# The down projection of a SwiGLU block: twelve token tiles taken in pairs, with seven block products a pair in place of eight

### What does this kernel compute?

```python
def rmsnorm(x, g):
    xf = x.astype(jnp.float32)
    y = xf * lax.rsqrt(jnp.mean(xf * xf, axis=-1, keepdims=True) + EPS)
    return (y * g.astype(jnp.float32)).astype(x.dtype)

def swiglu(h, w_gate, w_up, w_down):
    return (jax.nn.silu(h @ w_gate) * (h @ w_up)) @ w_down
...
        h2 = rmsnorm(x, norm_ffn_g[l])
        x = x + swiglu(h2, w_ffn_gate[l], w_ffn_up[l], w_ffn_down[l])
    return rmsnorm(x, norm_final_g)
```

### What does the change do?

Tiles 0 to 3 (and tile 16 on the even cores) keep the plain products, 22 matmuls for each half. Tiles 4 to 15 go in six pairs after them. A pair, two halves of the 2816 channels and two halves of the output columns make a 2 x 2 block product, and it is computed with seven block products of 11 matmuls. Its weight sums T1, T2, T4 and T3 (each 11 x 512 values a partition; T3 is written over a weight slab) are made once on VectorE between the plain tiles; its activation sums (four of 11 x 128 values a partition and pair) on GpSimd, into two sets of buffers. Three PSUM banks serve a pair; temporaries are copied or added from PSUM by ScalarE and VectorE between products, and three of the four output blocks need two additions on VectorE. The final scaling is one VectorE instruction for each half of a tile, with no part on GpSimd or ScalarE; the special end for the last tile goes. The residual is loaded into other buffers, two weight slabs go to other ring slots and are loaded earlier, and the scratch for dynamic DMA descriptors is 4096 in place of 8192.

```diff
-FD_SLOTS = {"fd00": "wo0", "fd01": "ga0", "fd02": "wab0", "fd10": "ga1", "fd11": "wab1", "fd12": "gb1"}
+FD_SLOTS = {"fd00": "wo0", "fd01": "ga0", "fd02": "wab0", "fd10": "ga1", "fd11": "gb0", "fd12": "wo1"}
...
+    def down_layout(self):
...
+        self.plain = [0, 1, 2, 3] + [n for n in range(16, self.NT)]
+        self.pairs = [(n, n + 1) for n in range(4, 16, 2)]
+        self.actr = m["arena"][:, 0:21 * TOK].rearrange("p (j t) -> p j t", t=TOK)
...
+        for k, (n1, n2) in enumerate(self.pairs):
+            self.xof[n1], self.xof[n2] = ((5, 6), (7, 8), (2, 3))[k % 3]
+        self.xwas = {}
...
+                    "S4": eleven(m["xs"][:, 0:1408])}]
+        self.dT = {nm: m["hT"][:, 5632 * i:5632 * (i + 1)].rearrange("p (c t) -> p c t", t=512) for i, nm in enumerate(("T1", "T2", "T4"))}
+        self.junk = [m["junk"][:, 512 * i:512 * (i + 1)] for i in range(2)]
+        self.squares = [(n, hf) for hf in range(2) for n in self.plain]
...
+    def fd(self, hf, a, z):
+        v = self.mem["ring"][self.slot[f"fd{hf}{a // 8}"]]
+        return v[:, a % 8 * 512:(a % 8 + z - a) * 512].rearrange("p (c t) -> p c t", t=512)
...
+    def sp_dout(self, E, n):
+        _, _, r0, w = self.TILES[n]
+        k = self.xof[n]
+        for hf in range(2):
+            E.wait_ge(self.s("dfin"), (n, hf))
+            for a, z in row_cuts(w):
+                E.e.dma_start(out=self.mem["out"][r0 + a:r0 + z, hf * 512:(hf + 1) * 512].rearrange("r (q t) -> r q t", t=256),
+                              in_=self.xh(n, hf)[a:z]).then_inc(self.s(f"do{k}").up(n, 16), 16)
...
+    def dve_down(self, E, n, hf):
+        CH, key = self.TILES[n][3], ("DN", n, hf)
+        v = self.xh(n, hf)
+        E.wait_ge(self.s(f"dx{self.xof[n]}"), n)
         E.wait_ge(self.full(key), key)
-        E.e.tensor_tensor(out=v, in0=self.ps(key)[0:CH, 0:w], in1=v, op=ALU.add).then_inc(self.evac(key).h, 1)
+        E.e.tensor_tensor(out=v, in0=self.psq(key, CH), in1=v, op=ALU.add).then_inc(self.evac(key).h, 1)
...
+    def dve_dT1(self, E):
+        T = self.dT["T1"]
+        for x in range(3):
+            for g in range(2):
+                self.pdone(E, 10, x, g)
+        self.w_wait(E, "fd00")
+        self.w_wait(E, "fd10")
+        E.e.tensor_tensor(out=T[:, 0:8, :], in0=self.fd(1, 0, 8), in1=self.fd(0, 0, 8), op=ALU.subtract).then_inc(self.s("dT").up("1a"), 1)
+    def dve_dT1b(self, E):
+        T = self.dT["T1"]
+        self.w_wait(E, "fd01")
+        self.w_wait(E, "fd11")
+        E.e.tensor_tensor(out=T[:, 8:11, :], in0=self.fd(1, 8, 11), in1=self.fd(0, 8, 11), op=ALU.subtract).then_inc(self.s("dT").up("1"), 1)
+    def dve_dT2(self, E):
+        T, T1 = self.dT["T2"], self.dT["T1"]
+        E.wait_ge(self.s("dT"), "1")
+        self.w_wait(E, "fd12")
+        E.e.tensor_tensor(out=T[:, 0:5, :], in0=self.fd(1, 11, 16), in1=T1[:, 0:5, :], op=ALU.subtract).then_inc(self.s("dT").up("2a"), 1)
+        E.e.tensor_tensor(out=T[:, 5:11, :], in0=self.fd(1, 16, 22), in1=T1[:, 5:11, :], op=ALU.subtract).then_inc(self.s("dT").up("2"), 1)
+    def dve_dT4(self, E):
+        T, T2 = self.dT["T4"], self.dT["T2"]
+        E.wait_ge(self.s("dT"), "2")
+        self.w_wait(E, "fd02")
+        E.e.tensor_tensor(out=T[:, 0:5, :], in0=self.fd(0, 11, 16), in1=T2[:, 0:5, :], op=ALU.subtract).then_inc(self.s("dT").up("4a"), 1)
+        E.e.tensor_tensor(out=T[:, 5:11, :], in0=self.fd(0, 16, 22), in1=T2[:, 5:11, :], op=ALU.subtract).then_inc(self.s("dT").up("4"), 1)
+    def dve_dT3(self, E):
+        key = ("DN", self.plain[-1], 1)
+        E.wait_ge(self.full(key), key)
+        E.wait_ge(self.s("dT"), "1")
+        for o, (a, z) in ((11, (0, 5)), (11, (5, 8)), (11, (8, 11))):
+            v = self.fd(1, a, z)
+            E.e.tensor_tensor(out=v, in0=self.fd(1, o + a, o + z), in1=v, op=ALU.subtract).then_inc(self.s("dT").up(f"3{a}"), 1)
+    def aq(self, n, h, a, z):
+        b, t, r0, CH = self.TILES[n]
+        if h == 1 and a == 10:
+            o = r0 - self.OFF[b]
+            return self.actv[21, b][:, o:o + CH].rearrange("p (c t) -> p c t", t=CH)
+        return self.actr[:, 11 * h + a:11 * h + z, r0:r0 + CH]
+    def pool_dS(self, E, k):
+        n1, n2 = self.pairs[k]
+        CH = self.TILES[n1][3]
+        S = {nm: v[:, :, 0:CH] for nm, v in self.dS[k % 2].items()}
+        if k == 0:
+            self.mul_done(E)
+            self.ffn_done(E)
+        elif k == 1:
+            for n in self.plain[0:2]:
+                E.wait_ge(self.s(f"do{self.xof[n]}"), n)
+        if k >= 2:
+            key = ("db", k - 2)
+            E.wait_ge(self.full(key), ("DP", k - 2, 4))
+        up = lambda i: self.s("dS").up((k, i))
+        E.e.tensor_tensor(out=S["S1"][:, 0:10, :], in0=self.aq(n2, 0, 0, 10), in1=self.aq(n2, 1, 0, 10), op=ALU.add).then_inc(up("1a"), 1)
+        E.e.tensor_tensor(out=S["S1"][:, 10:11, :], in0=self.aq(n2, 0, 10, 11), in1=self.aq(n2, 1, 10, 11), op=ALU.add).then_inc(up(1), 1)
+        E.wait_ge(self.s("dS"), (k, 1))
+        E.e.tensor_tensor(out=S["S2"], in0=S["S1"], in1=self.aq(n1, 0, 0, 11), op=ALU.subtract).then_inc(up(2), 1)
+        v = self.aq(n2, 0, 0, 11)
+        E.e.tensor_tensor(out=v, in0=self.aq(n1, 0, 0, 11), in1=v, op=ALU.subtract).then_inc(up(3), 1)
+        E.wait_ge(self.s("dS"), (k, 2))
+        E.e.tensor_tensor(out=S["S4"][:, 0:10, :], in0=self.aq(n1, 1, 0, 10), in1=S["S2"][:, 0:10, :], op=ALU.subtract).then_inc(up("4a"), 1)
+        E.e.tensor_tensor(out=S["S4"][:, 10:11, :], in0=self.aq(n1, 1, 10, 11), in1=S["S2"][:, 10:11, :], op=ALU.subtract).then_inc(up(4), 1)
+    DBANK = {1: "da", 2: "da", 6: "db", 7: "db", 4: "db", 5: "dc", 3: "dc"}
+    def pe_DP(self, E, k, r, bank=None):
+        n1, n2 = self.pairs[k]
+        CH = self.TILES[n1][3]
+        key = (self.DBANK[r], k)
+        S = self.dS[k % 2]
+        if k == 0:
+            self.mul_done(E)
+        if r in (3, 5, 6, 7):
+            E.wait_ge(self.s("dS"), (k, {5: 1, 6: 2, 7: 3, 3: 4}[r]))
+        if r in (4, 5, 6, 7):
+            E.wait_ge(self.s("dT"), {4: "4", 5: "1", 6: "2", 7: "38"}[r])
+        if r == 2:
+            E.wait_ge(self.s("ds1"), k)
+        elif r == 7:
+            E.wait_ge(self.s("du2"), k)
+        elif r == 3:
+            E.wait_ge(self.s("dt15"), k)
+        elif r == 4:
+            E.wait_ge(self.s("dc22"), k)
+        first = r in (1, 6, 5)
+        if first:
+            self.claim(E, key, bank)
+        for c in range(11):
+            if r in (1, 2, 4, 7):
+                n, h = {1: (n1, 0), 2: (n1, 1), 4: (n2, 1), 7: (n2, 0)}[r]
+                lhs = self.aq(n, h, c, c + 1)[:, 0, :]
+            else:
+                lhs = S[{5: "S1", 6: "S2", 3: "S4"}[r]][:, c, 0:CH]
+            if r in (4, 5, 6):
+                rhs = self.dT[{4: "T4", 5: "T1", 6: "T2"}[r]][:, c, :]
+            else:
+                hf, q = {1: (0, c), 2: (0, c + 11), 3: (1, c + 11), 7: (1, c)}[r]
+                rhs = self.fd(hf, q, q + 1)[:, 0, :]
+            i = E.e.matmul(self.ps(key)[0:CH, :], lhsT=lhs, rhs=rhs, start=(first and c == 0), stop=(c == 10), skip_group_check=True)
+        i.then_inc(self.full(key).up(("DP", k, r)), 1)
...
+    def act_ds1(self, E, k):
+        key, CH = ("da", k), self.TILES[self.pairs[k][0]][3]
+        self.dtemp_wait(E, k, "s1")
+        E.wait_ge(self.full(key), ("DP", k, 1))
+        E.e.activation(out=self.dtemp(k, "s1"), in_=self.psq(key, CH), func=AF.Copy).then_inc(self.s("ds1").up(k), 1)
+    def dve_du(self, E, k, nm):
+        bank, r = {"u2": ("db", 6), "t15": ("dc", 5)}[nm]
+        key, CH = (bank, k), self.TILES[self.pairs[k][0]][3]
+        self.dtemp_wait(E, k, nm)
+        E.wait_ge(self.s("ds1"), k)
+        E.wait_ge(self.full(key), ("DP", k, r))
+        E.e.tensor_tensor(out=self.dtemp(k, nm), in0=self.psq(key, CH), in1=self.dtemp(k, "s1"), op=ALU.add).then_inc(self.s("d" + nm).up(k), 1)
+    def dve_dC(self, E, k, w):
+        n1, n2 = self.pairs[k]
+        CH = self.TILES[n1][3]
+        n, hf = {"11": (n1, 0), "12": (n1, 1), "21": (n2, 0), "22": (n2, 1)}[w]
+        v = self.xh(n, hf)
+        E.wait_ge(self.s(f"dx{self.xof[n]}"), n)
+        if w == "11":
+            key = ("da", k)
+            E.wait_ge(self.full(key), ("DP", k, 2))
+            E.e.tensor_tensor(out=v, in0=self.psq(key, CH), in1=v, op=ALU.add).then_inc(self.s("dC11").up(k), 1)
+            return
+        bank, r, nm, dst, done = {"22": ("db", 7, "t15", "da", "dc22"), "12": ("dc", 3, "u2", "dc", "dc12"),
+                                  "21": ("db", 4, "s1", "db", "dc21")}[w]
+        key, to = (bank, k), (dst, k)
+        if w == "22":
+            E.wait_ge(self.s("dC11"), k)
+            E.wait_ge(self.s("dt15"), k)
+        elif w == "12":
+            E.wait_ge(self.s("du2"), k)
+        else:
+            E.wait_ge(self.s("dt15"), k)
+            E.wait_ge(self.s("du2"), k)
+        E.wait_ge(self.full(key), ("DP", k, r))
```

(281 more changed lines are left out.)

47 lines of the change are left out of this document (6 added, 41 removed).

### What does the profiler show before the change?

The page is one execution under the profiler, slowest core; times in us unless marked ns, Lnnn a source line. Parts: engine busy times, 40 slices in busy tenths (PEclk is TensorE's granted clock), DMA queues, the critical chain, the costliest instruction groups (busy, mean ns, idle before and its releaser), DMA issues.

```text
span 969.2 us, 18275 instructions; the slowest of 8 cores (960.7 to 969.2 us)
## 1 busy us (share of the span) xinstructions
PE 931.5 (96%) x5838; PEld 535.3 (55%) x5838; DVE 622.5 (64%) x1074; ACT 460.7 (48%) x880; POOL 169.3 (17%) x171
## 2 busy tenths in 40 slices
PE   4798999999999999999999989999999999999995
PEld 4464555555454565544445646666666665455444
DVE  5786688566777767544557888888888884111222
ACT  4896665666758484423534553333333332113443
POOL 2000000000000010310002638444444300421000
PEclk9898999999999999999999999999999999999998
DMA  9995215106000053304567334322322239400443
GB/s 203 222 223 150 81 60 100 31 3 129 1 2 1 1 95 81 88 29 125 161 164 147 121 76 71 54 51 42 49 45 44 45 71 232 128 1 22 166 160 115
DMA packets 36293, 87.00 MB, mean 90 GB/s; under 512 B 13504, under 2 KB 13504, under 8 KB 34272
## 3 DMA queue, kind: packets, MB, share of 16 engines
q0 software_dynamic: 7344, 33.03, 19.8%
q1 hardware_dynamic: 28728, 52.49, 17.6%
q10 hardware_dynamic: 120, 0.22, 0.1%
HBM read 100.02 MB, written 16.12 MB: 120 GB/s over the span
## 4 chain that ended last, share of the span: by engine, by line
PE 92%; DMA 2%; ACT 1%; issue 1%; SPq 0%; POOL 0%; DVE 0%; DVEq 0%; ACTq 0%; POOLq 0%
PE pf L480 28%; PE pf L1429 26%; PE pf L1589 15%; PE pf L488 9%; PE pf L1213 6%; PE pf L786 3%; PE pf L629 2%; DMA ring<-wall 2%; PE pf L394 1%; DMA ring<-xall 1%; PE pf L527 0%; PE pf L1065 0%; PE pf L732 0%; PE pf L1067 0%; PE pf L1022 0%
## 5 line engine op out<-in xcount | busy, mean ns | idle before, releaser
L480 PE MATMUL pf<-hT_sb,ring 128*128 128x512 bf16 (+1 forms) x1024 | 232.2, 373 | 0.0
L480 PEld LDWEIGHTS pf<-hT_sb,ring 128*128 128x128 bf16 x1024 | 98.8, 98 | 104.2 <-issue 1.7
L1589 PE MATMUL pf<-ring,arena_sb 128*128 128x512 bf16 (+2 forms) x726 | 152.2, 373 | 0.0
L1429 PE MATMUL pf<-hT_sb,ring 128*128 128x216 bf16 (+2 forms) x864 | 132.0, 302 | 3.7 <-DVE arena_sb L1479 3.7
L4700 POOL DMA_DIRECT2D ring<-wall x51 | 28.3, 558 | 538.7 <-PE pf L480 221.3
L1589 PEld LDWEIGHTS pf<-ring,arena_sb 128*128 128x128 bf16 (+1 forms) x726 | 76.2, 106 | 75.8
L1429 PEld LDWEIGHTS pf<-hT_sb,ring 128*128 128x128 bf16 x864 | 82.9, 98 | 41.3 <-issue 4.1
L1429 PE MATMUL pf<-ring 128*128 128x512 bf16 (+2 forms) x480 | 78.2, 302 | 2.4 <-ACT hT_sb L1309 1.3
L480 PE MATMUL pf<-arena_sb,ring 128*128 128x512 bf16 (+1 forms) x256 | 62.6, 371 | 0.0
L1213 PE MATMUL pf<-ring,arena_sb 128*128 128x512 bf16 (+1 forms) x256 | 60.0, 379 | 0.0
L1429 PEld LDWEIGHTS pf<-ring 128*128 128x128 bf16 x480 | 46.0, 98 | 23.4 <-issue 2.8
(11 more groups left out here) (221 smaller groups left out, 1555.0 us busy)
## 6 DMA issues: line engine op xcount, KB each, us to landing
ring<-wall POOLq DMA_DIRECT2D x15, 1024.0 KB, 12.0
ring<-xall SPq DMA_DIRECT2D x26, 512.0 KB, 6.3
ring<-wall POOLq DMA_DIRECT2D x26, 512.0 KB, 7.3
arena_sb<-xall SPq DMA_DIRECT2D x12, 512.0 KB
x1spill<-arena_sb SPq DMA_DIRECT2D x12, 512.0 KB
hT_sb<-x1spill SPq DMA_DIRECT2D x12, 256.0 KB, 10.5
ring<-x1spill SPq DMA_DIRECT2D x12, 256.0 KB
out<-ring SPq DMA_DIRECT2D x12, 256.0 KB, 2.2
```

What stands on the lines that cost most here:

```text
L480: i = E.e.matmul(v, lhsT=ring[:, o:o + 128], rhs=rhs[:, c, :], start=(c == 0), stop=(c == kc - 1))
L1429: i = E.e.matmul(v, lhsT=lhs[:, c * 128:(c + 1) * 128], rhs=rhs[:, c, :], start=(first and c == 0), stop=(c == 3), skip_group_check=True)
L1589: ins = E.e.matmul(self.ps(key)[0:CH, 0:w], lhsT=self.actv[c, b][:, o:o + CH], rhs=ring[:, z:z + w], start=(c == 0), stop=(c == 21))
```

### What were the times without the change?

| what | value |
|---|---|
| time, median of 3 runs | 971.63 us (970.57 to 971.65) |
| the profiled execution, its time | 970.8 us |
| its span, slowest core (core 7, an odd one) | 969.2 us |
| spans of the 8 cores | 960.7 to 969.2 us |
| TensorE matmul (PE) busy | 931.5 us, 96% |
| VectorE (DVE) busy | 622.5 us, 64% |
| ScalarE (ACT) busy | 460.7 us, 48% |
| GpSimd (POOL) busy | 169.3 us, 17% |
| chain of waits that ended last | PE 92%, DMA 2%, ACT 1%, issue 1% |
| down projection's matmuls (L1589) | 152.2 us, 15% of that chain |

### What did the forecast say?

TensorE was taken to bound the kernel, busy without a gap in the down projection. 971.6 - 14.0 (fewer matmuls) + 1.5 (late weight sums) + 2.0 (longer end) = 961.1 us; predicted 961, range 958 to 965.5, faster with 0.93.

### Did it help?

The edit hardly moved the run time (-0.39%).

The changed kernel takes 967.05 us, the kernel before beside it 971.1 us (medians of six executions each). Three of the twelve, two of the changed kernel and one of the kernel before, were slow by 5 to 19% (in those two the cores of one die ran at a lower clock); without them the medians are 966.64 and 970.57 us and the ratio is 0.9961, 95% interval 0.9946 to 0.9976. So the change is worth 3.9 us; 961 us, in a range of 958 to 965.5, had been forecast. In the profiled execution the odd cores span 963.7 to 965.0 us, the even ones 953.5 to 958.9 us.

What follows compares the result with a forecast made beforehand.

Steps and rivals of the forecast that it cites:

- The saving: TensorE's chain in the down projection: six pairs drop 66 matmuls at 0.213 us, 14.0 us less on every core.
- The end: Behind the last product: two additions, a square and two scalings, about 5 us in place of 3.0, so +2 us.
- the 1.5 us for the weight sums: First pair's fifth product: fourth sum and temporary some 3 us late at 6.0 us a sum, or in time; 1.5 counted.
- The rival I named: GpSimd's pair sums, slowed from 13.1 to 20 us, set the pace from the third pair; about 975 us; no separate chance.

### Why was the prediction wrong?

**The saving was right.** Six pairs with 77 matmuls in place of 88 were to take 14.0 us off TensorE's chain. These are the first matmul of the down projection before (core 7), and the first and the last group in the changed kernel with GpSimd's sums for the second pair held back and nothing else changed (core 3):

```profile
806.36 5.99 PE L1589 MATMUL pf<-ring,arena_sb 128*128 128x512 bf16 x27
```

```profile
806.96 38.15 PE L1641 MATMUL pf<-ring,arena_sb 128*128 128x512 bf16 x176
...
942.28 2.54 PE L1765 MATMUL pf<-hT_sb,arena_sb 128*108 128x512 bf16 x11
```

Before, the down projection ends at 958.5 us and takes 152.2 us; there it takes 137.9 us, 14.3 us less. That kernel takes 957.5 us against 969.4, 11.9 us less.

**The end was about right.** I had +2 us for the longer work behind the last product. From TensorE's end to the issue of the last store it is 4.8 us in place of 3.0, +1.8; to the end of the span it is some 1.1 us more.

**The wrong step is the 1.5 us for the weight sums: that place cost 10.2 us.** I priced the four sums at 6.0 us each, found the last, with the temporary behind it, about 3 us late for the first pair's fifth product at that rate and in time at a faster one, and took 1.5 us. The place was right. What the sum lacked is a wait of VectorE for GpSimd: it stood at nothing, without a reason. The rate is indeed faster: 0.58 ns a bf16 value, 3.2 us a sum, while GpSimd is idle. The Trainium skill, VectorE: DVE Perf Modes, in its section on the perf-mode tier table, gives 1224 ns for a `tensor_tensor` of 2048 bf16 values from SBUF, 0.60 ns a value; the trace agrees. But the fourth sum took 10.9 us and the two scalings ahead of it 3.4 us instead of 1.4, because GpSimd was making the second pair's activation sums in the same stretch.

**Main cause of the small gain.** In the traces here a VectorE instruction with two SBUF tensor inputs and a GpSimd instruction do not run at the same time; each waits until the one that the other has begun is over. It can be read off the changed kernel's timelines: the first part of the fourth weight sum, 1.5 us of work, starts at 847.70 us and takes 4.13 us, because GpSimd's instruction begun at 847.37 us ends at 850.48; the next two parts take 3.59 and 3.35 us for 1.0 us of work, each behind one more GpSimd instruction. All three end 0.8 to 1.4 us, about their own work, behind the end of a GpSimd instruction: whole turns, and not a slower pace for both. So the fifth product of the first pair, which needs that sum and the temporary behind it, waited 7.74 us. Behind the wait TensorE took 4.65 us for it, from start to next start, and 2.55 for the sixth, at 2.375 otherwise, with a granted clock of 0.50 and 0.93 in the two: 2.45 us more. Together 10.2 us, and 14.3 - 10.2 = 4.1. The longer end takes 1.1 of that; against it the down projection began 0.8 us earlier than before (805.0 against 805.8 us, the mean of the odd cores in the profiled executions), for which no cause is shown and which lies within the scatter of the cores before (803.6 to 807.4). That makes 3.8; 3.9 us were measured. With GpSimd's sums held back until the temporary is made, the fourth sum took 3.22 us, the gap and the slow product were gone, and the time was 957.5 us, 11.9 us less than before. With the first pair's sums moved onto the second and third weight sum besides, those went from 6.5 to 10.3 us, and the time was 961.2, 8.2 us less than before.

The Trainium skill, SBUF — State Buffer, section on SBUF's two separate sides, states this: GpSimd and VectorE share a port pair as an exclusive lock held for a whole instruction, which a VectorE instruction needs if it has two SBUF inputs, against a GpSimd one that reads SBUF. The trace agrees: turns of whole instructions, and 0.67 to 0.70 us beside GpSimd as without it for an addition with one input in PSUM.

**The rival I named was the wrong way round.** I gave GpSimd slowed by VectorE the small chance of a slower kernel, at 20 us a pair. GpSimd waits too (4.09 us beside the fourth weight sum for an instruction that took 2.85 in the first pair), but its four sums stay under the 16.6 us that TensorE takes for a pair: 15.1 us for the second pair, 13.3 for the fourth (13.1 had been estimated), and on core 7 no product waits for one. It was VectorE's wait that counted, at the one place where it stood on the chain. In the later pairs scalings also wait, two taking 5.2 us in place of 1.4, but without a gap on TensorE.

What stays open: why TensorE's clock fell behind the 7.74 us gap and also behind one of 5.21 us, and not behind one of 1.66, was only observed. And by the ratios to before the wait added to GpSimd returned some 8 us (5 to 11 with both intervals), not shown to be the whole 10.2.

### What carries over to other kernels?

When work is handed to GpSimd so that VectorE stays free, lay both timelines over each other and ask which VectorE instructions with two SBUF inputs meet it; each of them can wait for nearly one whole GpSimd instruction, here up to 2.7 us. Hold GpSimd back across the few VectorE instructions that TensorE waits for: one added wait was worth some 8 us here (from 0.9961 to 0.9876 of the kernel before, each beside its own runs of it). Moving the fourth sum and the temporary ahead of two scalings in VectorE's own order passed the wait on to the scalings and the next temporary, with no gain clear of the noise (0.9956).
